# Prompt attention moved in among the convolution's products, sample attention in among the qkv projections

### What is the reference?

```python
h = rms_norm(x, norm1) * (1 + sc1) + sh1
q, k, v, u, b_gate, g_attn, g_conv = in_projection(h, w_in, q_norm, k_norm, pos)   # q, k: norm per head, rope
attn = swa_prompt(q, k, v, sinks)          # prompt: window 128, blocks of 128 rows, 16 heads, 4 kv heads
# or swa_sample(q, k, v, win_k, win_v, sinks) for each sample: 128 cached keys and 4 new ones
conv_y = causal_conv(ext, conv_w, t)       # 3 taps over u = c_gate * x_conv
merged = sigmoid(g_attn) * (attn @ w_attn_o) + sigmoid(g_conv) * ((b_gate * conv_y) @ w_conv_o)
x = x + gt1 * (merged @ w_out)
h2 = rms_norm(x, norm2) * (1 + sc2) + sh2
x = x + gt2 * peer(h2, w_peer_q, sub_keys, peer_u, peer_v)   # 8 heads x 16 experts of 16384 per row
```

### What does the change do?

The stages are cut in another way. `qkv_stage` makes q, k and v of all tiles, the sample tile first, and writes those of the prompt tiles to DRAM (`qT_d`, `kT_d`, `v_rows`). It has ten steps (n = 0 to 9) of 12 slots; in each slot PE does a twelfth of a tile's projection. Turned q of the tile before stands after slot 6 and its k after slot 8. The attention of sample b is spread over 12 slots from slot 24 + 6b on. POOL's split of h into `hi_part` and `h_lo` is done per tile here (`keep_h`). `attn_conv_stage` loads q, k and v of tile c back while it works on channel chunk c, and places the pieces of the tile's attention after named blocks of that chunk's 15. The convolution has three PSUM banks in it in place of six, and loops on hardware counters are written out straight. The sample stage is gone as a stage.

```diff
-def qkv_attn_stage(nc, d, ident, w_qkv, hT, attnT, qk_s, v_s):
+def qkv_stage(nc, d, ident, w_qkv, h_hi, h_lo, attnT, qk_s, v_s):
...
+            def keep_h(n):
+                hold(pool, psT_free, use_of["h", n])
+                cols, part = dram_rows(n), hTc[n % 2][:, :, 0:rows_of(n)]
+                nc.gpsimd.tensor_copy(h_hi[:, :, cols], part).then_inc(hi_copied, 1)
+                hold(pool, hi_copied, n + 1)
+                nc.gpsimd.tensor_tensor(h_lo[:, :, cols], part, h_hi[:, :, cols].bitcast(F32), ALU.subtract).then_inc(h_kept, 1)
...
+            for n in range(NX + 1):
+                for q in range(SLOTS_N):
+                    if q == 0 and n:
+                        head_rms_of(n - 1)
...
+                    if q == 5 and n + 2 < NX:
+                        rms(n + 2)
+                    if q == 7 and n + 1 < NX:
+                        keep_h(n + 1)
...
+                    if q == 0 and n:
+                        sum_squares(n - 1)
+                    if q == 1 and n:
+                        norm_heads(n - 1)
+                    if q == 3 and n:
+                        rope(n - 1)
+                    if q == 7 and n + 2 < NX:
+                        make_h(n + 2)
...
+                    b = batch_at(slot, 2)
+                    if b is not None:
+                        shift_scores(b)
...
+                    if n < NX:
+                        project(n, q)
+                    if q == 3 and n + 1 < NX:
+                        turn_h(n + 1)
+                    if q == 6 and n >= 2:
+                        pe.wait_ge(roped, n)
+                        turn([qk[:, j * P:(j + 1) * P] for j in range(0, 8)], use_of["q", n - 1])
...
+                    b = batch_at(slot, 8)
+                    if b is not None:
+                        turn_probs(b)
+                    b = batch_at(slot, 11)
+                    if b is not None:
+                        weigh(b)
+                    b = batch_at(slot, 0)
+                    if b is not None:
+                        turn_cache(b)
+                    b = batch_at(slot, 2)
+                    if b is not None:
+                        score(b)
...
+            for c in range(DK):
+                for p in range(CONV_PARTS):
+                    for j in range(3):
+                        conv(c, p, j)
+                        slot = 3 * p + j
+                        if slot == 4:
+                            turn_probs(c, 0)
+                        if slot == 5:
+                            turn_probs(c, 1)
+                        if slot == 9:
+                            turn_probs(c, 2)
+                        if slot == 10:
+                            turn_probs(c, 3)
+                        if slot in (0, 1, 5, 6):
+                            score(c, (0, 1, 5, 6).index(slot))
+                        if slot == 7:
+                            weigh(c, 0)
+                        if slot == 12:
+                            weigh(c, 1)
...
+                split(c, 1)
+                soft_group(c, 0)
+                soft_group(c, 1)
+                normalise(c, 0)
+                split(c, 2)
+                normalise(c, 1)
                 for j in range(3):
...
+                    gate_conv(c, j)
+                soft_group(c, 2)
+                split(c, 3)
+                soft_group(c, 3)
+                normalise(c, 2)
+                normalise(c, 3)
+                split(c, 4)
+                taps(c)
+                split(c, 5)
+                for j in range(3):
+                    gate_y(c, j)
```

More of the change, by code:

```diff
@@ L285, in qkv_attn_stage @@
[L285 to L323, removed]
+        qT = m.sb("qT_made", [P, NH // 2, P])
+        kT = m.sb("kT_made", [P, NKV, P])
+        kc = [m.sb(f"k_cache{b}", [P, KVW]) for b in range(2)]
@@ L325, in qkv_attn_stage, with batch_at @@
+        uses = [("h", 0)]
+        for n in range(NX + 1):
+            uses += [("h", n + 1)] if n + 1 < NX else []
+            uses += [("q", n - 1), ("k", n - 1)] if n >= 2 else []
+        use_of = {what: at + 1 for at, what in enumerate(uses)}
+        def batch_at(slot, after):
+            b, rest = divmod(slot - after - 2 * SLOTS_N, 6)
+            return b if rest == 0 and 0 <= b < DEC_B else None
         block = ctx.enter_context(nc.Block())
-        def xrows(i, rows):
-            return d["x"][tile_rows(i, rows), :]
@@ L337, in _ @@
[L337 to L347, removed]
@@ L369, in _, with load_kc @@
[L369 to L375, removed]
+            def load_kc(b):
+                if b >= 2:
+                    sp.wait_ge(k_turned, b - 1)
+                sp.dma_start(kc[b % 2][:], d["cache_k"][b]).then_inc(kc_loaded[b % 2], 16)
@@ L377, in _ @@
+            sp.wait_ge(win_stored, 64)
+            sp.wait_ge(new_stored, 16 * 2 * DEC_B)
+            for stored in (v_stored, q_stored, k_stored):
+                sp.wait_ge(stored, 16 * NT)
         @block.scalar
         def _(act):
[L379 to L385, removed]
+            act.wait_ge(consts, 1)
@@ L600, in soft_group @@
[L600 to L615 removed]
+                QW = NH * HD
@@ new lines, in score @@
+            def score(i, g):
+                if g or i:
+                    pe.wait_ge(scores_moved, NKV * i + g)
+                if g == 0:
+                    pe.wait_ge(qk_loaded, 32 + 48 * i)
+                for a in range(GRP // 2):
+                    for b in range(2):
+                        half = slice(b * HD, (b + 1) * HD)
+                        mm = nc.tensor.matmul(psS[:, 2 * b + a, :], qT[half, 2 * g + a, :], kband[half, g, :, :].rearrange("p b n -> p (b n)"), start=True, stop=True)
+                mm.then_inc(scores, 1)
```

1198 lines of the change are left out of this document (593 added, 605 removed).

### What did one profiled run look like?

How to read it: one execution, slowest core, us unless ns; L and a number is a source line. 1 busy time by engine, 2 the same in 40 slices (tenths; PEclk the granted TensorE clock), 3 DMA queues, 4 the chain that set the end, 5 groups by cost and what they waited for, 6 DMA issues and landing times.

```text
span 4250.4 us, 45011 instructions
## 1 busy us (share of the span) xinstructions
PE 3071.8 (72%) x16270; PEld 1499.4 (35%) x16270; DVE 2561.1 (60%) x6437; ACT 527.6 (12%) x1589; POOL 1106.6 (26%) x1191
## 2 busy tenths in 40 slices
PE   4787769999998866666666666666666666656665
PEld 1343349999994422222212222122222212111111
DVE  1456642222422677777777777777777777767765
ACT  1244421111200100000000000000000000000000
POOL 0111120000000033333333333333333333333332
PEclk8899859999999988888888888888888888878877
DMA  8000011111236399999999999999999999989998
GB/s 320 28 12 10 4 61 66 61 65 64 92 126 246 120 376 417 416 408 416 413 413 413 415 411 414 418 406 417 412 414 412 413 411 413 410 358 414 414 417 341
DMA packets 203076, 1259.98 MB, mean 296 GB/s; under 512 B 27791, under 2 KB 38655, under 8 KB 65727
## 3 DMA queue, kind: packets, MB, share of 16 engines
q0 software_dynamic: 152064, 1107.36, 63.5%
q1 hardware_dynamic: 50810, 150.04, 10.0%
HBM read 1226.42 MB, written 32.93 MB: 296 GB/s over the span
## 4 chain that ended last, share of the span: by engine, by line
DMA 31%; PE 20%; issue 7%; POOL 5%; DVE 2%; ACT 0%; DVEq 0%; POOLq 0%; ACTq 0%
DMA rows<-in_uv,ids 31%; PE acc_peer L1881 11%; PE ps_h_spread L1869 7%; POOL rows L1819 5%; DVE rows L1924 1%; PE ps_query L1359 1%; DMA h2T_now<-h2T_d 1%; PE ps_scores L1379 0%; DVE dots L1924 0%; PE ps_query L1367 0%; ACT qT_p L1394 0%; DVE x_now L1955 0%; DVE acc_peer L1953 0%; DVEq L1935 0%; DVE pair_scores L1444 0%
## 5 line engine op out<-in xcount | busy, mean ns | idle before, releaser
L1924 DVE CUSTOM_DVE_ANT_0 rows<-rows,ps_h_spread 128x1024 f32<-128x1024 f32 x1056 | 1279.9, 1220 | 661.6 <-DMA rows<-in_uv,ids 339.1
L1819 POOL DMA_INDIRECT rows<-in_uv,ids x1056 | 994.2, 941 | 1755.1 <-PE acc_peer L1881 1484.2
L1869 PE MATMUL ps_h_spread<-h_now,ident 32*128 32x512 f32 x4224 | 737.2, 772 | 892.3 <-DVE dots L1924 892.0
L1881 PE MATMUL acc_peer<-rows,coef_spread 128*32 128x512 f32 x4224 | 778.2, 876 | 2.7 <-DVE coef_spread L1941 2.7
L1869 PEld LDWEIGHTS ps_h_spread<-h_now,ident 32*128 32x128 f32 x4224 | 186.1, 206 | 1218.2 <-DVE dots L1924 1152.4
L1881 PEld LDWEIGHTS acc_peer<-rows,coef_spread 128*32 128x32 f32 x4224 | 144.7, 145 | 615.1 <-issue 506.2
L1359 PE MATMUL ps_query<-wide,h2T_now 128*128 128x256 f32 (+1 forms) x1152 | 318.9, 404 | 25.9 <-DMA h2T_now<-h2T_d 15.4
L975 PE MATMUL conv_bank<-hi_part,w_hi 128*128 128x352 f32 x960 | 310.4, 323 | 3.2 <-DVE w_lo L968 3.2
L975 PE MATMUL conv_bank<-h_lo,w_hi 128*128 128x352 f32 x960 | 308.2, 321 | 0.0
L975 PE MATMUL conv_bank<-hi_part,w_lo 128*128 128x352 f32 x960 | 307.9, 321 | 0.0
L1359 PEld LDWEIGHTS ps_query<-wide,h2T_now 128*128 128x128 f32 (+1 forms) x1152 | 199.1, 189 | 271.6 <-issue 233.8
(11 more groups left out here) (208 smaller groups left out, 3211.5 us busy)
## 6 DMA issues: line engine op xcount, KB each, us to landing
w_raw<-in_w_units SPq DMA_DIRECT2D x56, 512.0 KB, 3.6
rows<-in_uv,ids POOLq DMA_INDIRECT x1056, 11.1
wide<-in_w_ada SPq DMA_DIRECT2D x6, 2048.0 KB, 16.7
w_ada<-in_w_ada SPq DMA_DIRECT2D x6, 2048.0 KB, 17.6
gates_d<-gate_tanh SPq DMA_DIRECT2D x16, 528.0 KB, 2.7
gate<-gates_d SPq DMA_DIRECT2D x16, 528.0 KB, 4.1
w_qkv<-in_w_qkv SPq DMA_DIRECT2D x3, 2048.0 KB, 20.0
merged_d<-merged SPq DMA_DIRECT2D x8, 528.0 KB, 5.5
```

Of the source, the lines that this page charges most:

```text
L1819: nc.gpsimd.indirect_dma_start(ring[r][:], None, d["uv"], bass.IndirectOffsetOnAxis(ap=top.idsT[t % 2][:, n:n + 1], axis=0)).then_inc(land ...
L1869: mm = nc.tensor.matmul(psB[g % 2][:, c * HALF:(c + 1) * HALF], bc(ident[at:at + NS, col:col + 1], [NS, P]), h2[t % 2][at:at + NS, c * HAL ...
L1881: mm = nc.tensor.matmul(acc[NS * i:NS * i + NS, c * HALF:(c + 1) * HALF], spread[q % 4][:, i, :], ring[(G * q + i) % R][:, D + c * HALF:D ...
L1924: nc.vector.tensor_tensor_reduce(ring[r][:, 0:D], ring[r][:, 0:D], psB[g % 2][:], 1.0, 0.0, ALU.mult, ALU.add, a[q % 2][:, i:i + 1]).then_ ...
```

### How long did it take before?

| what | value |
|---|---|
| median of 3 runs | 4255.35 us (4254.72 to 4256.46) |
| profiled execution, its own time | 4252.19 us |
| its span, first to last instruction | 4250.4 us |
| PE busy | 3071.8 us (72%) |
| DVE busy | 2561.1 us (60%) |
| ACT busy | 527.6 us (12%) |
| POOL busy | 1106.6 us (26%) |
| granted TensorE clock, mean | 0.854 |

### Faster or slower?

Faster: a run takes 3.3% less time than it did.

| what | before | after |
|---|---|---|
| median | 4255.03 us (4251.21 to 4256.46, 4 runs) | 4113.56 us (4112.07 to 4118.38, 4 runs) |
| ratio of times | | 0.9671, 95% interval 0.9654 to 0.9688 |
| profiled execution, its own time | 4252.19 us | 4118.38 us |

What follows compares the result with a forecast made beforehand. PE waiting on attention's chain bounds the kernel ahead of a full convolution; 336.4 us of qkv steps, 8.3 of hand-over and 566.6 of convolution end 95.8 us earlier, giving 4156.4, median 4160 us; own range 4125 to 4200, wider 4115 to 4210.

Steps and rivals of the forecast that it cites:

- What bounds the kernel: Before the convolution, PE waits on attention's chain over four engines; covering products stand in another stage, 459.6 us of them.
- 72 insertions: Convolution: nine attention insertions per chunk break the float32r stream, two switches of 0.1 us each, 14 us in all.
- Waits per chunk: Convolution with attention: PE waits priced at nothing, 6 us to spare at the tightest place; range 0 to 3 us.
- (c): Convolution: in-order queues expose waits of 6 us per chunk, 4208 us; chance 0.18.
- (d): Convolution: DVE's split of the third weight unit runs late, 16 us per chunk, slower at 4288 us; chance 0.04.
- the sample steps: qkv stage, steps 2 to 5 with two sample batches each: a 4.1 us wait, 35 us a step, 140 us.
- the 3.1 of hold: qkv stage: POOL's split of h, released while DVE rotates, holds DVE's rotation products, adding 3.1 us to the chain.
- A sample batch: qkv stage: PE time of one batch of sample attention, taken as 3.5 us, between 3.2 and 6.4.
- The tail: End of qkv stage: step 9 without projection, 25 us, then barrier, first weight unit and its splits, 8.3 us.
- (b): qkv stage: head chain covered, PE waits under 3 us at 2.4 GHz, eight steps 5 us shorter, 4120 us; chance 0.14.
- (a): Whole kernel: the prediction's own sum holds, 4160 us; chance 0.62.
- (e): qkv stage: stays as latency-bound as before, nine steps of 44 us, win gone, 4255 us; chance 0.02.

Runs made afterwards that it cites:

- the third experiment: All sample attention placed behind the projections of all tiles, in added steps, against the kernel after the change: 4186.22 us.
- The first experiment: Prompt attention of each tile run by itself ahead of its channel chunk, no convolution products between its pieces, against the kernel after: 4262.69 us.

### Why the prediction came out as it did

The forecast was 4160 us, faster, by a sum that was to be 4156.4 for the profiled execution. That one took 4118.4 us, the median is 4113.56, under the forecast's own range and 1.4 us under the lower end of the wider one, 4115 to 4210. So the direction and the path were right and the win was forecast too small. Of the 38.0 us between 4156.4 and 4118.4, the qkv stage has 34.4 and the convolution 4.3; what lies behind gives 0.7 back. By its steps:

**What bounds the kernel, and the convolution: right.** Forecast 566.6 us, measured 562.3. The products kept 0.159 us apiece, attention came to 93 us by the rows used, and what is left, 562.3 - 459.6 - 93 = 9.7 us, is the price of 72 insertions, as an estimate 0.13 us each, where I took 0.2. Waits per chunk: none, as priced. Two experiments show that this was not given: 4.1 us of wait a chunk if the first probabilities are asked for two or three blocks earlier, all of the win if nothing lies between. Rivals (c) and (d) met nothing.

**The qkv stage: right in kind, 34 us too long.** It should have ended at 427.0 us, and did at 392.6. By its terms: until the first product 14.5 us for 17.4; step 0 24.4 for 24; step 1 30.6 for 32; steps 2 to 5 126.2 for 140; step 6 27.3 for 34; steps 7 and 8 58.4 for 64; from there to the convolution 28.9 for 33.3.

The step that failed is that of the sample steps, "the chain is 16.0 + 2.5 + 3.1 = 21.6 us against PE's arrival at 13.1 + 4.4 of sample work = 17.5; wait 4.1", with half-clock time behind it. Steps 3 to 5 have no wait; step 2 has one of 2.98 us. The rows of step 3 of the kernel after:

```profile
196.62 1.02 ACT L428 ACTIVATE wide<-psT_qkv 128x1024 f32<-128x1024 f32 x1 [7.32 <-PE psT_qkv L678]
...
198.22 0.63 ACT L500 ACTIVATE S_s<-S_s 16x528 f32<-16x528 f32 x1
...
198.85 1.04 ACT L424 ACTIVATE wide<-wide 128x1024 f32<-128x1024 f32 x1
...
200.37 1.23 DVE L608 TENSOR_TENSOR qk_k_twice<-sq,rot 128x1024 f32<-128x1024 f32 x1
200.47 1.54 POOL L522 TENSOR_TENSOR rs<-rs,neg_half 128x1 f32<-128x1 f32 x1
...
201.51 0.68 DVE L609 TENSOR_TENSOR qk_k_twice<-sq,rot 128x512 f32<-128x512 f32 x1
201.96 1.13 POOL L527 CAST hi_part<-wide 128x1024 fp32r<-128x1024 f32 x1
...
203.17 2.35 POOL L529 TENSOR_TENSOR h_lo<-wide,hi_part 128x1024 fp32r<-128x1024 f32 x1
203.34 2.75 DVE L638 TENSOR_TENSOR S_s<-S_s,rden_s 16x528 f32<-16x528 f32 x1
203.41 1.04 PE L678 MATMUL psT_qkv<-ident,qk_k_twice 128*128 128x128 f32 x8
```

I had put POOL's split at the rotation in every step. Read upwards: the split (L527) stands on POOL behind the root mean square of the next x (L522), which needs ACT's square (L424), which stands behind the exp of the sample's scores (L500) and behind ACT's move of the turned h (L428), for which PE has sample work to do first. Counted from a step's start, the third move of qkv, the split starts at 17.3 us here (201.96 - 184.63) and at 12.4 in the step without sample work of the third experiment (224.05 - 211.63). Of these 4.9 us, 4.2 are there already at the move of h (12.0 against 7.8), and the exp and its neighbours on ACT add 0.6. In step 2 it is the other way: the move of h comes 1.8 us later and the exp adds 2.2. Either way the split comes when the rotation has just ended, and it holds the sample's normalisation, for which PE does not wait.

PE is done with the third projection block at 184.5 us and goes on to the next group, 0.1 us ahead of the move at 184.63, where the prediction has 0.6. The chain ends at 202.2 us, 17.7 us after the block: the 21.6 of the prediction less the 3.1 of hold, the 0.5 and a rest of 0.3. PE comes to the turned q 18.9 us after the block and not 17.5, since 5.5 us of sample work stand between, two weighings among them, where I had counted 4.4. So the forecast wait of 4.1 us went by 3.9 us of a shorter chain and 1.4 us of a later PE, and 1.2 us are to spare. The order of queues that says both was open to me: I priced the hold by POOL's own queue and did not follow what it waits for.

The hold itself was well sized. Where no sample work shifts it, it is in the trace: in step 7 of the kernel after,

```profile
315.77 1.47 DVE L595 TENSOR_TENSOR rot<-sq,sin 128x640 f32<-128x640 f32 x1
316.64 2.80 POOL L529 TENSOR_TENSOR h_lo<-wide,hi_part 128x1024 fp32r<-128x1024 f32 x1
317.16 2.96 DVE L596 TENSOR_TENSOR rot<-sq,sin 128x640 f32<-128x640 f32 x1
...
323.56 1.97 PE L678 MATMUL psT_qkv<-ident,qk_k_twice 128*128 128x128 f32 x8 [5.43 <-DVE qk_k_twice L609]
```

1.47 + 2.96 us for two operations that take 0.81 each: 2.8 us of hold for the 3.1, a wait of 5.4 for the 6.0, and the transposes at 1.97 us as in the earlier trace rows. The split stands here at the first operations of the rotation and not at the last, since no x is left to normalise ahead of it. Step 8 has no split beside the rotation, and waits 3.52 us.

**The other terms were mis-sized.** A sample batch measured (31.1 - 23.3) / 2 = 3.9 us for 3.5, in steps that PE fills. The sample steps are 13.8 of the stage's 34 us. Step 6, 6.7 us too long in the forecast, was given a wait that it hasn't. Steps 7 and 8, 5.6 us: step 8 turns no h and has no hold. The tail, 4.4 us: the last chain wait was 15.5 us for 16.0, and all that follows it took 13.4 for 17.3. The start, 2.9 us: PE's wait for the first h, now that of the small sample tile, is 18.5 us and was 22.8.

**The last 8 us are scatter between runs, as far as the runs tell.** I put the median 3.2 us above the profiled execution, as before; after, it lies 4.8 below it. The four runs after lie 6.3 us apart, those before 5.3.

**Rivals.** (b), 4120 us, is nearest to the time, and its condition, PE waits under 3 us, held in steps 1 to 6 but for the sample tile's 5.20 us, not in 7 and 8. That its number comes so near is in part luck: the eight steps gave 27.5 of its 40 us, and the rest came from the start, the tail, the convolution and the scatter. It got 0.14 because I judged the split's place by one rule for all steps. (a) describes the steps without sample work: taken without it, all eight waited. (e) did not come: no step is over 33 us. The first experiment, 4263 us, lost the win too, but in the convolution's stage and by another way.

### What carries over to other kernels?

A chain over several engines brings no waits if its pieces are laid into a stage that one engine fills, with more work between two pieces than the chain needs from one to the next; count that slack at the tightest place, and add to the waits what the clock costs that falls behind them. Here that was 20 us for 33 us of waits with the probabilities early, and 44 for 99 us of idle time with attention taken out from among the products (392.6 to 1097.6 us of that kernel, PE busy 606.2 us for 562.3). When an operation is to collide with another, follow what it waits for through all queues in each kind of step: work added on other engines, here on PE ahead of the turned h and on ACT, can move it out of the way, or, as the batches at eleven slots, into it. Instructions of one purpose, here the turned q of the prompt tiles and that of the sample tile, can stand at different places: list them all before saying that a cure has nothing left to cure.

### What the chip showed that I had not expected

DVE and POOL alternated. In the kernel without sample work in its steps, POOL's cast of h took 2.05 us and its subtraction 3.19, where one tile's share of the earlier trace rows is 0.88 and 2.18; DVE's last two operations of the rotation took 1.94 and 2.82 us for 1.23 and 0.68. Each operation ended about its own duration after the other engine's had: the cast ends at 226.10, 0.89 us after L598's end at 225.21; the subtraction at 229.38, 2.19 after L608's at 227.19; L609 at 229.93, 0.55 after the subtraction's. So each waited for the whole of the other, and POOL loses too: 2.2 us over its two operations, DVE 2.9. The Trainium skill ("SBUF — State Buffer", "Who interferes with whom") has this as an exclusive lock in both directions; the trace agrees, and adds that with work waiting on both sides they took turns.

Sample work of 7.8 us of PE in a step cost 0.4 us: it replaced 5.5 us of wait and about 2 us of work at 1.2 GHz. Batches every 11 slots, about one a step, made the stage 18.4 us longer, not shorter.
